# Small loads on another queue, idle products moved, and six conditioning tiles turned together in a two-layer trunk

**Profiler page.** One profiled execution on the slowest core, in us unless ns is written; L12 is line 12 of the kernel. 1 busy time (PEld: TensorE's weight loads), 2 busy tenths in 40 slices (PEclk: granted clock), 3 DMA queues, 4 the chain that ended last, 5 costly groups with the idle time before them and its releaser, 6 DMA issues.

```text
span 1567.3 us, 24479 instructions
## 1 busy us (share of the span) xinstructions
PE 1504.0 (96%) x10627; PEld 864.8 (55%) x10628; DVE 405.8 (26%) x903; ACT 216.0 (14%) x423; POOL 82.7 (5%) x105
## 2 busy tenths in 40 slices
PE   8999999999999999999998899999999899998996
PEld 6645777776688755454442443443466734566432
DVE  6792443221255546223010100010100010200202
ACT  3332200000331154220000000000000010000001
POOL 5260000000000012000000000000000000000000
PEclk9999999999999999999999999999999999999999
DMA  9777676765834425359999999979999999999995
GB/s 335 235 268 268 220 268 221 262 215 198 312 109 160 138 91 202 112 228 405 406 411 410 408 412 408 410 282 399 412 411 407 407 413 408 409 412 403 411 399 220
DMA packets 160078, 489.88 MB, mean 313 GB/s; under 512 B 15888, under 2 KB 18896, under 8 KB 147664
## 3 DMA queue, kind: packets, MB, share of 16 engines
q1 hardware_dynamic: 153024, 482.52, 79.9%
q10 hardware_dynamic: 6928, 5.56, 1.3%
HBM read 486.97 MB, written 1.08 MB: 311 GB/s over the span
## 4 chain that ended last, share of the span: by engine, by line
PE 88%; DMA 5%; DVE 4%; issue 2%; SPq 1%; ACT 0%; POOL 0%; DVEq 0%; POOLq 0%
PE bank L1910 28%; PE bank L1402 22%; PE bank L1946 14%; PE bank L1638 5%; DMA ring<-in_moe_w_down 5%; PE bank L1753 4%; PE bank L1818 4%; PE bank L1882 2%; PE bank L1927 1%; SPq L485 1%; PE bank L1409 1%; PE bank L1427 1%; PE bank L1768 1%; PE bank L1416 1%; PE bank L1628 1%
## 5 line engine op out<-in xcount | busy, mean ns | idle before, releaser
L1910 PE MATMUL bank<-ring,arena 128*32 128x256 f32 (+3 forms) x3280 | 334.4, 418 | 14.6 <-issue 8.5
L1402 PE MATMUL bank<-arena,ring 128*128 128x256 f32 x1264 | 279.4, 380 | 1.3 <-ACT arena L719 1.0
L1402 PEld LDWEIGHTS bank<-arena,ring 128*128 128x128 f32 x1264 | 237.4, 190 | 33.5 <-ACT arena L719 1.5
L1910 PEld LDWEIGHTS bank<-ring,arena 128*32 128x32 f32 (+1 forms) x3280 | 151.0, 119 | 188.9 <-issue 141.6
L1946 PE MATMUL bank<-ring,arena 128*32 128x256 f32 (+1 forms) x1744 | 197.3, 452 | 7.7 <-DMA ring<-in_moe_w_down 6.4
L1319 DVE TENSOR_TENSOR arena<-arena,bank 128x512 f32<-128x512 f32 (+2 forms) x44 | 24.4, 576 | 608.6 <-PE bank L1910 608.6
L1910 PE MATMUL bank<-arena 128*32 128x256 f32 (+2 forms) x1584 | 163.4, 429 | 2.3 <-DMA arena<-in_moe_w_gate 1.5
L1946 PEld LDWEIGHTS bank<-ring,arena 128*32 128x32 f32 (+1 forms) x1744 | 82.8, 119 | 113.2 <-issue 78.8
L1910 PEld LDWEIGHTS bank<-arena 128*32 128x32 f32 (+1 forms) x1584 | 76.1, 121 | 83.7 <-issue 52.3
L859 ACT ACTIVATE arena<-bank 128x512 f32<-128x512 f32 (+2 forms) x44 | 21.1, 508 | 585.3 <-PE bank L1927 529.0
L1638 PE MATMUL bank<-ring,arena 128*128 128x512 f32 x176 | 76.9, 594 | 1.5 <-PE bank L1402 1.5
(11 more groups left out here) (305 smaller groups left out, 1092.5 us busy)
## 6 DMA issues: line engine op xcount, KB each, us to landing
ring<-in_moe_w_down SPq DMA_DIRECT2D x86, 1024.0 KB, 18.4
ring<-in_moe_w_gate SPq DMA_DIRECT2D x82, 1024.0 KB, 19.3
ring<-in_moe_w_up SPq DMA_DIRECT2D x70, 1024.0 KB, 18.6
ring<-in_ada_w SPq DMA_DIRECT2D x24, 2048.0 KB, 9.2
arena<-in_moe_w_up SPq DMA_DIRECT2D x42, 1024.0 KB, 18.8
arena<-in_moe_w_gate SPq DMA_DIRECT2D x30, 1024.0 KB, 19.5
arena<-in_moe_w_down SPq DMA_DIRECT2D x26, 1024.0 KB, 18.5
ring<-in_m_w_in SPq DMA_DIRECT2D x12, 2048.0 KB, 8.1
```

The source lines that it names most:

```text
L1402: ins = mm(out_, l, r, start=i == 0, stop=i == len(pairs) - 1, **kw)
L1910: ins = mm(ps[base + b // per][m * h:m * h + m, w * (b % per):w * (b % per) + w], hcur3[:, kc, m * b:m * b + m], sl[:, kc - half * rows, w ...
```

**Old kernel.**

| what | before |
|---|---|
| median of 3 runs | 1569.94 us (1566.73 to 1572.81) |
| the profiled execution's own time | 1569.05 us |
| its span | 1567.3 us |
| TensorE busy (share of the span) | 1504.0 us (96%) |
| VectorE busy | 405.8 us (26%) |
| ScalarE busy | 216.0 us (14%) |
| GpSimd busy | 82.7 us (5%) |
| moved by DMA | 489.88 MB, mean 313 GB/s |

**Computes.**

```python
for layer in range(DEPTH):
    mod = (jax.nn.silu(c) @ ada_w[layer] + ada_b[layer])[:, None, :]
    sh_m, sc_m, g_m, sh_f, sc_f, g_f = jnp.split(mod, 6, axis=-1)
    h = _modulate(x, norm_g[layer, 0], sh_m, sc_m)
    y = _pool_s5_block(h, ...) if layer % 2 == 0 else _mamba2_mixer(h, ...)
    x = x + g_m * _rmsnorm(y, norm_g[layer, 1])
    h = _modulate(x, norm_g[layer, 2], sh_f, sc_f)
    y = _swiglu(h, ...) if layer % 2 == 0 else _moe_swiglu(h, ...)   # top 2 of 8 experts
    x = x + g_f * _rmsnorm(y, norm_g[layer, 3])
```

```python
bbr = fr[..., None] * br - fi[..., None] * bi
bbi = fr[..., None] * bi + fi[..., None] * br
bu_r = jnp.einsum("bsgh,gph->sbgp", uf, bbr)
_, _, xr, xi = lax.associative_scan(_complex_combine, (a_r, a_i, bu_r, bu_i), axis=0)
```

**Change tried.**

- The ten small loads move from SyncE's queue to ScalarE's, behind x and ahead of `log_step` and the S5 input matrices; their order changes. SyncE issues the first tile at once.
- The idle products ahead of the turn of the rows go from 36 to 28; six are added behind conditioning tile 3, ahead of the first projection.
- Conditioning tiles 4 to 9 are multiplied by a window of `c_wide`, which holds silu(c) in one of 63 columns, so that tile i fills row i - 4 of each column group, and all six add up in one PSUM bank. One copy and four products with `pick` (the sum over the four groups) turn all six behind the loop. `pick` is made at the start rather than in layer 1.
- The idle products in the last step of the loop use another PSUM bank.

```diff
--- before.py
+++ after.py
@@ -34,7 +34,7 @@
 NE = 8
 EH = 3584
 RING = 7
-WARM_ROWS, WARM_C, WARM_NORM, WARM_ADA, WARM_GATHER, WARM_ROUTE = 36, 10, 16, (11, 6), 8, 8
+WARM_ROWS, WARM_C, WARM_NORM, WARM_ADA, WARM_GATHER, WARM_ROUTE = 28, 10, 16, (11, 6, 6), 8, 8
 WARM_PART, WARM_LOGIT, WARM_SCAN = 3, 8, 3
 TILE = 4096
 S5_SLOTS = 4
@@ -87,7 +87,7 @@
 
 def turn_of(i):
 
-    return i if i < NADA - 2 else i - 2 if i < NADA + 2 else i - 10
+    return min(i, 4) if i < NADA else i - 7 if i < NADA + 2 else i - 15
 
 
 SUMMED = list(range(NADA - 2, NADA)) + list(range(NADA + 2, 2 * NADA - 2))
@@ -220,6 +220,7 @@
         hT = area(0, KC, TOK)
         yT = area(0, KC, TOK)
         ct = area(2048, NQ, 2, 32)
+        c_wide = area(5120, KC, 64)
         band = area(8192, 4, NB, TOK)
         u_tok = area(10240, NB, HALF)
         uT = area(11264, 4, TOK)
@@ -298,7 +299,7 @@
         LOGIT, EXPS, SEL, GATE, POS, RANK = range(6)
 
         names = """small_in x_dec_in step_dec_in s5_in c_in pw_dec_in l1_in consts t_iota rows_turned cols_ready cT_zero c_ready
-            ada_copied ada_turned ada_summed mod_ready inv_ready band_ready
+            ada_copied ada_turned ada_summed mod_ready inv_ready band_ready pick_ready
             step_exp step_ready mag_ready inv_tail turn_ready turn_sin tab_ready tab_sin bx_zero bx_ready b_turned bt_ready c_turned ct_zero ct_ready
             xn_ready turned hT_low hT_high gs_ready u_mm u_ready pool_mm pool_in_ready pool_out_mm pool_out
             bu_mm z_ready neg_ready q_ready q_last y_mm yskip ys_ready glu_mm glu_sig yT_ready gg_ready grow_mm grow_ready
@@ -417,21 +418,6 @@
                 "z": lambda n: (w_cols(a["m2_w_in"][0], n * HALF, HALF), KC, HALF),
                 "m2out": lambda n: (w_rows(a["m2_w_out"][0], n * HALF, 4), 4, D),
             }
-            def by_p(v):
-                return v.rearrange("(r p) -> r p", p=P)
-
-            def small(dst, src):
-                sp.dma_start(dst, src).then_inc(s["small_in"], 16)
-            small(rows[120:128, 1, :], by_p(a["c"][0]))
-            small(rows[0:96, 0, :], a["ada_b"].rearrange("l (r p) -> (l r) p", p=P))
-            small(rows[0:64, 1, :], a["norm_g"].rearrange("l i (r p) -> (l i r) p", p=P))
-            small(rows[96:112, 0, :], a["s5_lam_re"][0].rearrange("(r g) n -> r (g n)", g=2))
-            small(rows[112:128, 0, :], a["s5_lam_im"][0].rearrange("(r g) n -> r (g n)", g=2))
-            small(rows[64:68, 1, :], by_p(a["pool_scale"][0]))
-            small(rows[68:72, 1, :], by_p(a["s5_d"][0]))
-            small(rows[72:88, 1, :], by_p(a["m2_norm_g"][0]))
-            small(rows[88:120, 1, :], by_p(a["m2_conv_b"][0]))
-            small(rows[:, 2, :], a["m2_conv_w"][0].rearrange("k (r p) -> (k r) p", p=P))
             for i, (kind, n, sl) in enumerate(TILES):
                 src, k, w = sources[kind](n)
                 if LAST_USER[i] is not None:
@@ -607,7 +593,20 @@
             def load(dst, src, name):
                 act.dma_start(dst, src).then_inc(s[name], 16)
 
+            def by_p(v):
+                return v.rearrange("(r p) -> r p", p=P)
+
             load(x[:, :, :], a["x"][0].rearrange("(b p) d -> p b d", p=P), "x_dec_in")
+            load(rows[120:128, 1, :], by_p(a["c"][0]), "small_in")
+            load(rows[96:112, 0, :], a["s5_lam_re"][0].rearrange("(r g) n -> r (g n)", g=2), "small_in")
+            load(rows[112:128, 0, :], a["s5_lam_im"][0].rearrange("(r g) n -> r (g n)", g=2), "small_in")
+            load(rows[0:96, 0, :], a["ada_b"].rearrange("l (r p) -> (l r) p", p=P), "small_in")
+            load(rows[0:64, 1, :], a["norm_g"].rearrange("l i (r p) -> (l i r) p", p=P), "small_in")
+            load(rows[64:68, 1, :], by_p(a["pool_scale"][0]), "small_in")
+            load(rows[68:72, 1, :], by_p(a["s5_d"][0]), "small_in")
+            load(rows[72:88, 1, :], by_p(a["m2_norm_g"][0]), "small_in")
+            load(rows[88:120, 1, :], by_p(a["m2_conv_b"][0]), "small_in")
+            load(rows[:, 2, :], a["m2_conv_w"][0].rearrange("k (r p) -> (k r) p", p=P), "small_in")
             load(log_step, a["s5_log_step"].broadcast_to([P, 2 * NQ]), "step_dec_in")
             for i, n in enumerate(("s5_b_re", "s5_b_im")):
                 load(b_raw[:, i], a[n][0].rearrange("(q g) n h -> (g n) q h", g=2), "s5_in")
@@ -655,11 +654,12 @@
                     c.inc(f(dst[:, HALF * h:HALF * h + HALF], ps[base + h][:, :], ACT.Copy), "grow_ready")
 
 
-            act.wait_ge(s["cT_zero"], 3)
+            act.wait_ge(s["cT_zero"], 4)
             act.wait_ge(s["x_dec_in"], 16)
             squares(0)
             act.wait_ge(s["cols_ready"], 1)
             c.inc(f(cT[:, :, 0], cols[:, 1, C_C:C_C + KC], ACT.Silu), "c_ready")
+            c.inc(f(c_wide[:, :, 31], cols[:, 1, C_C:C_C + KC], ACT.Silu), "c_ready")
             act.wait_ge(s["step_dec_in"], 16)
             for h in range(2):
                 rows_h = slice(64 * h, 64 * h + 64)
@@ -734,8 +734,8 @@
                     pool_to_sbuf(q // 2 - 2)
                 if q in (5, 7, 9, 11):
                     pool_scaled(q // 2 - 2)
-                if q in ADA_AT:
-                    ada(ADA_AT[q])
+                if q == NQ - 1:
+                    ada(NADA - 3)
                 if q in (6, 10, 14):
                     gelu((q - 6) // 4)
             negate(NQ - 1)
@@ -743,7 +743,7 @@
             for m in range(4):
                 act.wait_ge(s["glu_mm"], m + 1)
                 c.inc(f(uT[:, m], ps[m][:, 0:TOK], ACT.Sigmoid), "glu_sig")
-            act.wait_ge(s["ada_turned"], NADA - 2)
+            act.wait_ge(s["ada_turned"], turn_of(NADA - 3) + 1)
             grow_rows(1, grow)
             act.wait_ge(s["q_ready"], 2 * NQ - 1)
             act.wait_ge(s["q_last"], 1)
@@ -974,6 +974,7 @@
 
             c.inc(v.memset(cT[:, :, :], 0.0), "cT_zero")
             c.inc(v.memset(eps[:, :], EPS), "cT_zero")
+            c.inc(v.memset(c_wide, 0.0), "cT_zero")
             c.inc(v.memset(quarter_turn[:, :], TWO_PI / 4), "cT_zero")
             dve.wait_ge(s["rows_turned"], 1)
             c.then(v.tensor_copy(cols[:, :, :], bank(0, 3, P)), "cols_ready")
@@ -1032,6 +1033,8 @@
                 c.then(tt(tS, tS, tC, ALU.subtract), step)
                 c.inc(stt(tC, tS, -1.0, tS, ALU.mult, ALU.max), "tab_ready" if quarter % 2 else step)
             table_turns(0)
+            dve.wait_ge(s["consts"], 2)
+            c.inc(v.tensor_reduce(pick[:, :], ident.rearrange("p (j r) -> p r j", j=4)[:, 0:NE, :], AX.X, ALU.add), "pick_ready")
             mods(0, 4)
             scale_cols(1, 1, mod[:, 0, 1], norm_col(0, 0))
             hT_low(1, mod[:, 0, 0])
@@ -1133,8 +1136,6 @@
 
 
             scale_cols(4, MODS1, mod[:, 1, 4], norm_col(1, 2))
-            dve.wait_ge(s["consts"], 2)
-            c.inc(v.tensor_reduce(pick[:, :], ident.rearrange("p (j r) -> p r j", j=4)[:, 0:NE, :], AX.X, ALU.add), "rwg_ready")
             c.inc(tt(rwg, rw[:, :, :], gs[:, :].unsqueeze(2).broadcast_to([P, KC, NE]), ALU.mult), "rwg_ready")
             r_bias = bro[:, 3 * HEADS:3 * HEADS + NE]
 
@@ -1427,6 +1428,24 @@
                         ins = mm(ps[6][32 * j:32 * j + 32, :], cT[:, kc, :], w[:, kc, :], start=half == 0, stop=half == 1)
                 ins.then_inc(s["tile_used"], 1)
 
+            def ada_rows(i):
+
+                w, r = slot(arrived(ADA[i]), KC, HALF), i - 4
+                for half in range(2):
+                    for j in range(4):
+                        kc = 2 * j + half
+                        ins = mm(ps[6][32 * j:32 * j + 32, :], c_wide[:, kc, 31 - r:63 - r], w[:, kc, :],
+                                 start=i == 4 and half == 0, stop=i == NADA - 3 and half == 1)
+                ins.then_inc(s["tile_used"], 1)
+
+            def ada_rows_turned():
+                pe.wait_ge(s["ada_copied"], turn_of(NADA - 3) + 1)
+                pe.wait_ge(s["pick_ready"], 1)
+                for k in range(4):
+                    ins = mm(ps[7][:, 16 + k:4 * (NADA - 2):4], modparts[0][:, P * k:P * k + P], pick[:, 0:NADA - 6],
+                             start=True, stop=True)
+                ins.then_inc(s["ada_turned"], 1)
+
             def ada_turn(i):
                 pe.wait_ge(s["ada_copied"], turn_of(i) + 1)
                 if i in (NADA, 2 * NADA - 2):
@@ -1460,7 +1479,7 @@
                 ins = turn(ps[0][:, P * i:P * i + P], rows[:, i, :], ident[:, :])
             ins.then_inc(s["rows_turned"], 1)
             stay_warm(WARM_C, 5)
-            pe.wait_ge(s["c_ready"], 1)
+            pe.wait_ge(s["c_ready"], 2)
             pe.wait_ge(s["consts"], 9)
             def b_turn(i):
 
@@ -1479,6 +1498,7 @@
                     stay_warm(WARM_ADA[i - 1], 5)
             ada_mm(3)
             ada_turn(3)
+            stay_warm(WARM_ADA[2], 5)
 
             w = slot(arrived(AT["mixin", 1]), KC, HALF)
             for m in range(4):
@@ -1544,7 +1564,7 @@
                                 (q + 1, 1, 0), (q + 1, 1, 1)):
```

(12 more changed lines are left out.)

**Outcome.** New time over old: 1.0044, so close to no change.

The changed kernel takes 1576.49 us (median of 20 runs, 1572.67 to 1580.31) against 1570.54 us before (20 runs, 1566.73 to 1572.81). The ratio of the runs is 1.0044, with a 95% interval of 1.0036 to 1.0053: 0.0044 x 1570.54 = 6.9 us slower (5.7 to 8.3); the two medians differ by 6.0 us. The predicted 1573.5 us was on the right side, and the time lies in the range of 1565 to 1581.

A forecast was written before the change was run, and what follows sets the result against it. VectorE's preparation of the S5 coefficients was taken to set the first projection, a shift there reaching the end whole: +7.5 - 1 - 3 + 0.3 = +3.8 us, so 1573.5 us, range 1565 to 1581.

The forecast's parts named there:

- land near 33 us: Start: 4096 S5 matrix packets beside the tiles take 24.5 us from about 9 us; VectorE takes them up at 25.69: +7.5 us.
- predicted 167 per us: ScalarE's DMA queue beside the tiles: 835 packets in 5 us, the rate assumed for the S5 input matrices.
- the estimated 9 us: Start of ScalarE's queue: x and the small loads were estimated to occupy it until about 9 us, ahead of the matrices.
- 2.5 us, swallowed: TensorE's start: eight fewer idle products save 2.5 us, which the matrices' later landing swallows.
- Six idle products ahead of the projection: -1 us: First projection chain, 5.38 us against 3.46 for the next: may win 1.9, counted -1 as TensorE may go idle again.
- The loop: -3 us: S5 loop: VectorE waits 4.7 us for TensorE; without six turns and their waits for copies, 3 goes away.
- counted at +0.3: Added work of the change: the new reduction and the second Silu together cost about 0.3 us.

**Why the prediction was right in direction and mechanism, and which terms were off.**

**The main cause, shown.** The change let the weight tiles run from the start and put x and ten small loads ahead of the two S5 input matrices on ScalarE's queue. These matrices come in 4096 packets of 64 bytes, and beside the tiles the queue moves 169 packets per us, where it moved 1819 in one us ahead of them. The first projection began 10.3 to 11.7 us later in three traces of the changed kernel (48.62, 49.00 and 50.03 us instead of 38.34), and the first product behind the S5 loop 7.3 to 9.5 us later. With these two loads alone put ahead of the tiles the kernel took 1567.06 us instead of 1576.49; with the same bytes at the same place in packets of 1 KB, 1566.67. With only the small loads put back it took 1566.16, a ratio of 0.9974 to the kernel before: the move of the loads costs 1.0044 / 0.9974 = 0.70%, 11 us, and the rest of the change gives 4 back (2.4 to 5.8).

**The matrices "land near 33 us": +7.5 us. Right mechanism, mis-sized; the start lost 10.3 to 11.7.** The rate held (predicted 167 per us, measured 169), the landing did not: the matrices were taken up at 36.7 to 39.4 us. They started later than the estimated 9 us: by 12 us ScalarE's queue had moved 893 packets, and 960 stand ahead of the 4096. And the last packets trailed: by 34 us 4733 of 5056 had passed, and the other 323 took until 39.3. VectorE made up a part: behind the wait it needed 8.9 us to the projection's first input instead of 12.0, as GpSimd was quiet by then.

**What the prediction left out: ScalarE is held by the issue.** Issuing the second matrix kept ScalarE busy for 8.3 to 8.6 us instead of 4.16, ahead of its work on x and c. So silu(c) came at 22.3 to 22.6 us instead of 13.77, and the conditioning products on TensorE started 7.4 to 7.7 us later than before (15.31), after an idle stretch. They began at a granted clock of 0.50, that is 1.2 GHz (22 to 24 us in one trace, all of 20 to 30 us in the other two), and the first of them took 3.33 to 3.64 us instead of 1.92. That chain ended last in two of the three traces, VectorE's wait for the matrices in the third. Both come from the same packets; how the loss would divide if only one were taken away is open. Issuing the matrices behind silu(c) gave 1582.85 us: they then landed at 44.7 us, and VectorE waited 13.1 us for them.

That the time came so near is in part luck. VectorE's own path was late too: it stood ready for the matrices at 32.6 us instead of 25.69, because it needed ScalarE's late results. So this second delay, which had no term in the sum, would by my estimate from these two times have moved the start by some 7 us alone, about the +7.5 that was counted for the landing; no run shows it by itself. VectorE's gain of 3 us behind the wait had no term either and went the other way.

**Eight idle products fewer: "2.5 us, swallowed". Right in effect.** It brought nothing, but one step earlier than was thought. In the changed kernel TensorE waited for the last small load, which now stands behind x on ScalarE's queue, and turned the rows 0.68 us earlier than before (12.66):

```profile
11.98 0.90 PE L1479 MATMUL bank<-ident,ring 128*128 128x128 f32 x3 [2.22 <-DMA ring<-in_m_conv_w]
```

The later waits swallow what is left. With the small loads put back it didn't appear either: the rows were turned 1.95 us earlier, but TensorE then waited 2.8 us for conditioning tiles, and the projection began at 38.41 us instead of 38.34.

**Six idle products ahead of the projection: -1 us, with the risk that a longer wait undoes it. Right.** Where TensorE still waited 3.07 us behind them, the first chain took 5.38 us, as before, with a granted clock of 0.50 for most of it (50 to 52 us); where it waited 1.00 us or less, 3.62 to 3.72, a gain of 1.7 to 1.8 us. No run changes these six products alone, so that they make the gain is argued.

**The loop: -3 us. Mis-sized: -1.2.** Of VectorE's 4.7 us of waits for TensorE, 2.20 and 1.26 lay in the first steps, ahead of the copies and turns that the change removes; they are there after it at the same length. Only the later two, 0.20 and 1.02 us, could go, and went (VectorE in the kernel before):

```profile
96.80 0.69 DVE L1056 TENSOR_TENSOR arena<-bank,ring 128x512 f32<-128x512 f32 x1 [0.20 <-PE bank L1566]
...
105.14 0.69 DVE L1056 TENSOR_TENSOR arena<-bank,ring 128x512 f32<-128x512 f32 x1 [1.02 <-PE bank L1566]
```

The sum of such waits was read as if all of them stood beside the turns.

**The sum.** For the fastest of the three traces of the changed kernel: +10.28 at the projection, -1.76 for its first chain, -1.21 in the loop: +7.31 us behind the loop. The other two give +8.72 and +9.45, against one trace of the kernel before whose execution was 1.5 us faster than its median; the ratio of the runs gives +6.9. With the small loads put back the first product behind the loop starts 2.81 us earlier than before (121.59 instead of 124.40 us): +0.07 at the projection, -1.66 for its first chain, -1.22 in the loop. The prediction's +3.8 fell short at two terms, the start and the loop, and both in the same direction. The new reduction and the second silu(c), counted at +0.3, took 0.20 us each.

**What to carry to other kernels.**

Look for loads of many tiny packets before a bulk stream is moved up. Here they passed at the stream's packet rate, whatever their bytes, and both another layout (1566.67 us) and a place ahead of the stream (1567.06 us) took the loss back. The engine that issued them was held meanwhile; doing its own early work first did not help (1582.85 us), since the load then landed later still, while an issue on SyncE, whose only early work is issuing the tiles, did. And of a sum of waits count only those that stand where the change acts.

**What the runs showed of the hardware.**

- ScalarE came free from the issue of the second matrix, 2048 small packets, after 4.16 us in the kernel before, where SyncE's queue had moved only 0.09 MB by then, and after 8.34 us beside the tiles. By then its queue had moved 1566 of 4544 packets and 1474 of 5056. The first matrix, of the same size, took 0.46 and 0.52 us to issue, and the second in 128 packets 0.45 us.
- VectorE's operations on two operands of 128x256 took 1.37 us beside a busy GpSimd (before, 26.45 us) and 0.42 us with GpSimd quiet (after, 39.86 us). The Trainium skill, page "GPSIMD Engine Reference", section "Key points", says that the two share their SBUF interfaces; these numbers agree.
- The first products behind the convolutions of layer 1, the same instructions, took 3.67 us before and in one trace of the changed kernel, and 5.35 and 5.37 us in the other two. TensorE had been idle ahead of them for 2.97 us before and for 2.85 us in all three others. Where they took 5.37 us the granted clock was 0.50 (559 to 561 us), and before the change it was 1.00 throughout. That is 1.7 us of difference between executions that the change does not explain.
